# First block of a two-block transformer kernel: all rows of x scaled before they are turned, and the latents taken over whole rows of h

## The chip, the cores and the metric

The kernel runs on one core of a Trainium2 chip. Its engines are TensorE (PE in the rows; PEld is its weight load), VectorE (DVE), ScalarE (ACT), GpSimd (POOL) and SyncE (SP, which here only issues transfers). The metric is the device time of one execution in microseconds (us), lower is better.

## The reference, cut to what matters

The whole program is two transformer blocks on 1024 tokens of width 1024. The change touches the first steps of the first block alone:

```python
mod = jax.nn.silu(c) @ w_ada[l] + b_ada[l]
shift1, scale1, gate1, shift2, scale2, gate2 = jnp.split(mod, 6, axis=-1)
h = rms_norm(x, norm1_g[l]) * (1.0 + scale1[:, None, :]) + shift1[:, None, :]
z = h @ w_in[l]
c_q, c_kv, k_pe, dq, dk, dv = jnp.split(z, offsets, axis=-1)
```

`rms_norm` divides every row of x by its root mean square and multiplies by a gain. `c_q` and `c_kv`, 256 columns each, are the latents: four chunks of 128 columns. All that follows (queries, keys, attention, experts, the second block) comes after them and is the same in both kernels.

## The kernel before, in words

Engines run their own instruction lists, written by hand; an instruction waits on semaphores, and whatever stands behind it on its engine waits too. `diff_attention` begins with a stage that makes h and the latents. P is 128, T and D are 1024, `KD` = 8 chunks of the width, `NT` = 8 row tiles of x, `HALF` = 512, `HK` = 4.

**The modulation.** The 4 MB of `w_ada` for shift and scale come as sixteen transfers of 512 KB (`sec`): halves q = 0 and 1 of the columns, eight row groups t each. `add_section(q, t)` adds both parts of one into `acc` on VectorE (two instructions of 128x512; L1032 for t = 0, L1035 after). TensorE then sums over partitions by 16 matmuls with one moving column (`section(q)`, L474), and `columns(q)` makes four columns each of shift (`g.mod`) and of (1 + scale) times gain (`a_col`).

**x.** A row tile is squared and summed on ScalarE (`square`, L720), turned on TensorE by eight 128x128 transposes (`turn_x`, L459) into `ps`, and copied to `full` (`copy_x`, L730 on ScalarE, L1022 on VectorE). The roots of four tiles are made at once; their inverses become diagonals (L1017), which four matmuls with ones spread over all partitions (`spread_roots`, L465), and ScalarE copies them to `rbc`. Tiles 0 to 3 are done first, tiles 4 to 7 later, one turn after each of the first four blocks of latent matmuls.

**h.** For a chunk k and a span of tokens, `h_scaled` (VectorE, L1054) multiplies `full` by `a_col` and `rbc`; `h_leading` (ScalarE, L744) adds the shift and rounds to `h_t[0]`; `h_rest` (VectorE, L1060) makes the remainder `h_t[1]`. Spans are the first half of the tokens for k = 0 to 3, then the second half, then whole rows for k = 4 to 7 (`ORDER`).

**Latent weights.** Two transfers of 1 MB; `lat_w_leading` (ScalarE, L739) rounds a chunk, GpSimd makes the remainder (L293).

**Latents.** `three_passes` (L113) issues three matmuls of 128x512 for a chunk k, a latent chunk c and a half of the tokens: 192 in all. TensorE takes 48 on the first half with turns between, then 36 of the second half (c = 1, 2, 3), `section(1)`, the 12 for c = 0 (its bank `po` also holds the sums of the sections), and 96 for k = 4 to 7. Then `project` starts the query, key and value projections (output `ad_pj`, weights `ad_w`).

Of the kernel before, what the change touches and what calls it, by code (L numbers as in the profile page):

```python
# [15 lines left out]
P = 128  # L16
T = 1024
# [112 lines left out]
def diff_attention(nc, g, a, h_t, h_at, jobs):  # L130
# [12 lines left out]
    with ExitStack() as ctx:  # L143
# [13 lines left out]
                 "c_ready sq rt inv spread rb_done rb_copied x_turned x_copied rows_turned vec_ready "  # L157
# [4 lines left out]
         c_ready, sq, rt, inv, spread, rb_done, rb_copied, x_turned, x_copied, rows_turned,  # L162
# [53 lines left out]
        rbc = nc.alloc_sbuf_tensor_at("m_rbc", [P, T], F32, offset=v_at)  # L216
# [12 lines left out]
        diag = [narrow_rows[:, j // 2, j % 2 * P:(j % 2 + 1) * P] for j in range(4)]  # L229
        HK = KD // 2  # L230
        ORDER = [(k, hf) for hf in range(2) for k in range(HK)] + [(k, 2) for k in range(HK, KD)]
# [15 lines left out]

        def x_turn_at(n):
            if n < 4:
                return ps[:, n % 2, :].rearrange("p (a c) -> p a c", a=2)  # L250
            return ps[:, 1, :].rearrange("p (a c) -> p a c", a=2)
# [21 lines left out]
        with nc.Block(no_gpsimd_drain=True) as block:  # L273
# [54 lines left out]
            def _(sp):  # L328
# [58 lines left out]
                sp.wait_ge(spread, NT)  # L387
# [55 lines left out]
            def _(pe):  # L443
# [8 lines left out]
                def turn_x(n):  # L452
                    pe.wait_ge(x_in[n], 16)
                    if n >= 4:
                        pe.wait_ge(x_copied, n)
                    elif n >= 2:
                        pe.wait_ge(x_copied, n - 1)
                    for k in range(KD):
                        o = pe.transpose(x_turn_at(n)[:, k // HK, k % HK * P:(k % HK + 1) * P], x_rows[:, n, k * P:(k + 1) * P], g.ident[:])  # L459
                    o.then_inc(x_turned, 1)  # L460

                def spread_roots(b):
                    pe.wait_ge(spread, 4 * b + 4)
                    for j in range(4):
                        o = pe.matmul((pj[:], pss[:, halves[1]])[b][:, j * P:(j + 1) * P], g.ones[:], diag[j], start=True, stop=True)  # L465
# [3680 lines left out]
```

## Time and profile before

| What | us |
|---|---|
| median of 3 runs | 2505.71 (2505.2 to 2509.43) |
| the profiled execution's own time | 2508.09 |
| span of the profiled execution | 2506.4 |
| around the span | 1.69 |
| mean granted clock of TensorE | 0.963 of full |

The page gives busy time of each engine in the span; a timeline lists instructions in order, neighbours of one kind merged, with the start, the length to the end of the last one, and in brackets how long the engine was idle before and what ended it. The first merged matmul of a row may start while the one before still drains. A granted clock of 1.00 is 2.4 GHz and of 0.50 is 1.2 GHz.

### The profile page before, as it was taken

What the parts mean: (1) busy time and instruction counts of PE and PEld (TensorE: products, weight loads), DVE (VectorE), ACT (ScalarE), POOL (GpSimd) and SP (SyncE); (2) the same over time, 40 slices, a digit from 0 to 9 for tenths busy, and PEclk for the clock granted to TensorE, in tenths of its full rate; (3) what the DMA queues carried; (4) which work ended last, traced back from release to release, by engine and by line L of the source; (5) the groups of instructions that cost most, each with busy time, mean ns of one, the idle gap of its engine ahead of it and who ended that gap; (6) DMA issues with size and microseconds to landing.
All of it is one profiled execution on the core that took longest, in us unless ns stands there. A gap on an engine that the chain in (4) does not pass through costs nothing. (4 is left out here: it accounts for less than half of the span.)

```text
span 2506.4 us, 31726 instructions
## 1 busy us (share of the span) xinstructions
PE 2315.1 (92%) x10602; PEld 1865.9 (74%) x10602; DVE 1826.0 (73%) x2210; ACT 1279.8 (51%) x1723; POOL 523.9 (21%) x482
## 2 busy tenths in 40 slices
PE   6989997988887699999999689999999999999997
PEld 5767765777665588888888568887877888887886
DVE  6588885666676799999999775454357666664988
ACT  4366664566522588888888551111653333333444
POOL 1662000885010111111110200000024233223000
PEclk8999997999898799999999799999999999999999
DMA  7352121339365899999999844333323223237442
GB/s 255 90 159 55 44 91 44 96 109 328 120 207 183 312 412 411 412 411 412 412 412 411 348 157 138 121 113 132 96 68 92 75 78 98 75 126 258 154 143 110
DMA packets 238062, 486.64 MB, mean 194 GB/s; under 512 B 21635, under 2 KB 127568, under 8 KB 237202
## 3 DMA queue, kind: packets, MB, share of 16 engines
q1 hardware_dynamic: 204194, 365.71, 40.7%
q0 software_dynamic: 27440, 98.62, 11.7%
q10 hardware_dynamic: 6336, 21.11, 2.1%
q8 instruction: 55, 0.90, 0.1%
q14 instruction: 37, 0.30, 0.0%
HBM read 403.30 MB, written 76.56 MB: 191 GB/s over the span
## 5 line engine op out<-in xcount | busy, mean ns | idle before, releaser
L2490 ACT ACTIVATE e_w<-e_raw 128x1024 fp32r<-128x1024 f32 x384 | 406.7, 1062 | 121.0 <-PE e_pgu L113 59.0
L2426 DVE TENSOR_TENSOR e_w<-e_raw,e_w 128x1024 fp32r<-128x1024 f32 x384 | 450.9, 1222 | 16.5 <-ACT e_w L2490 10.4
L113 PE MATMUL e_pgu<-e_w,e_xt 128*128 128x512 f32 x1536 | 360.7, 395 | 4.2 <-DVE e_xt L2434 4.2
L113 PEld LDWEIGHTS e_pgu<-e_w,e_xt 128*128 128x128 f32 x1536 | 288.2, 189 | 64.2 <-DVE e_xt L2434 2.8
L113 PE MATMUL s_ps<-h,s_w 128*128 128x512 f32 x1152 | 266.8, 392 | 3.8 <-DVE h L2866 3.8
L113 PEld LDWEIGHTS s_ps<-h,s_w 128*128 128x128 f32 x1152 | 215.7, 188 | 50.2 <-DVE h L2866 5.1
L113 PE MATMUL w_ps<-w_out,w_ring 128*128 128x512 f32 x1056 | 244.1, 390 | 2.2 <-DVE w_ring L3658 2.2
L113 PEld LDWEIGHTS w_ps<-w_out,w_ring 128*128 128x128 f32 x1056 | 198.2, 188 | 45.0 <-DVE w_out L3665 3.0
L113 PE MATMUL w_ps<-w_out 128*128 128x512 f32 x924 | 211.7, 392 | 2.7 <-DVE w_out L3852 2.6
L113 PEld LDWEIGHTS w_ps<-w_out 128*128 128x128 f32 x924 | 174.5, 189 | 39.8 <-DVE w_out L3850 3.0
L113 PE MATMUL w_ps<-y,w_ring 128*128 128x512 f32 x816 | 196.0, 398 | 4.3 <-ACT w_h L3424 3.0
L113 PEld LDWEIGHTS w_ps<-y,w_ring 128*128 128x128 f32 x816 | 154.2, 189 | 42.0 <-ACT w_h L3424 3.2
L113 PE MATMUL e_py<-e_w,e_att 128*128 128x512 f32 x768 | 182.7, 394 | 1.6 <-DVE e_att L2443 1.6
L113 PEld LDWEIGHTS e_py<-e_w,e_att 128*128 128x128 f32 x768 | 142.0, 188 | 29.9 <-issue 1.9
L113 PE MATMUL ad_pj<-h,ad_w 128*128 128x512 f32 (+1 forms) x552 | 136.1, 401 | 3.2 <-DVE ad_w L893 3.2
L113 PEld LDWEIGHTS ad_pj<-h,ad_w 128*128 128x128 f32 (+1 forms) x552 | 99.2, 183 | 36.5 <-issue 7.7
L3431 ACT ACTIVATE w_ring<-w_h 128x512 fp32r<-128x512 f32 x80 | 50.3, 631 | 143.6 <-PE w_ps L113 132.7
L2357 POOL COPY e_idx<-rows 128x1 uint32 x30 | 32.1, 1068 | 431.5 <-PE e_px L2369 431.5
L3658 DVE TENSOR_TENSOR w_ring<-w_raw,w_ring 128x512 fp32r<-128x512 f32 x76 | 88.3, 1189 | 17.6 <-ACT w_ring L3431 17.6
L113 PE MATMUL w_ps<-w_out,y 128*128 128x512 f32 x384 | 94.0, 405 | 6.5 <-DVE w_out L3640 6.3
L3233 POOL DMA_DIRECT2D ffn_rows<-w_act x24 | 13.6, 567 | 409.3 <-DVE w_act L3704 241.9
L687 ACT ACTIVATE ad_e<-ad_ps,ad_nm 128x1024 f32<-128x1024 f32 x64 | 71.4, 1116 | 44.1 <-DVE ad_nm L980 40.9
(481 smaller groups left out, 4078.3 us busy)
## 6 DMA issues: line engine op xcount, KB each, us to landing
e_raw<-in_w_expert_gate_dram SPq DMA_DIRECT2D x128, 512.0 KB, 12.5
e_raw<-in_w_expert_up_dram SPq DMA_DIRECT2D x128, 512.0 KB, 11.9
e_raw<-in_w_expert_down_dram SPq DMA_DIRECT2D x128, 512.0 KB, 12.3
w_raw<-in_ffn_w_gate_up_dram SPq DMA_DIRECT2D x48, 512.0 KB, 6.1
y_rows<-am_zrow SPq DMA_DIRECT2D x4, 4352.0 KB, 33.5
y_rows<-e_yo ACTq DMA_DIRECT2D x32, 512.0 KB, 6.7
section_rows<-in_ada_w_dram POOLq DMA_DIRECT2D x32, 512.0 KB, 3.9
raw_rows<-in_w_ada_dram POOLq DMA_DIRECT2D x24, 512.0 KB, 3.9
```

The source lines that it names most:

```text
L113: o = pe.matmul(out, stat[i], mov[j], start=start and n == 0, stop=stop and n == 2)
L687: act.activation(e0[b][:] if m == 0 else e1[:], ps[:, m, :], ACT.Exp, bias=nm[:, b, m:m + 1], scale=scale, accum_out=sm[:, b, m:m + 1]).th ...
L2357: pool.tensor_copy(idx[b][:], g.rows[:, ds(2 * i + b, 1)]).then_inc(idx_ready, 1)
L2426: dve.tensor_tensor(w[1][:, slot % CUT], raw[:, slot], w[0][:, slot % CUT].bitcast(F32), ALU.subtract).then_inc(low, 1)
L2490: act.activation(w[0][:, slot % CUT], raw[:, slot], ACT.Copy).then_inc(high, 1)
L3233: pool.dma_start(g.a_dram[ds(f, 1)].squeeze(0)[:, cols], act_rows[:, b, cols]).then_inc(a_out[b], 16)
L3431: act.activation(ring[0][:, to], src, ACT.Copy).then_inc(high, 1)
L3658: dve.tensor_tensor(ring[1][:, to], src, ring[0][:, to].bitcast(F32), ALU.subtract).then_inc(low, 1)
```

## The change

All eight tiles of x are loaded ahead of the modulation rows. Each tile gets a root of its own (`square_root`, one column) and a reciprocal of its own (`inverse`); ScalarE then scales the tile in place (`scale_x`), and only then TensorE turns it and VectorE copies it, all eight copies. Diagonals, spreading and `rbc` are gone. Scaling by `a_col` and adding the shift become one VectorE instruction without a second tensor (`modulate`), `h_leading` becomes a plain copy, `h_rest` a subtraction. The latents run over both halves of the tokens at each chunk k; the first-half sections are added between and after the copies, the second-half sections between the chunks of h. The diff, cut to its core:

```diff
-        ORDER = [(k, hf) for hf in range(2) for k in range(HK)] + [(k, 2) for k in range(HK, KD)]
+        ORDER = [(0, 0), (0, 1)] + [(k, 2) for k in range(1, KD)]
...
                 def load_section(q, t):
                     if q:
-                        sp.wait_ge(sq, t + 1)
                         sp.wait_ge(x_turned, t + 1)
...
-                for n in range(4):
+                for n in range(NT):
                     sp.dma_start(x_rows[:, n, :], x_v[n]).then_inc(x_in[n], 16)
-                for t in range(KD):
+                for t in range(4):
                     load_section(0, t)
...
                 load_lat_w(0)
-                for n in range(4, NT):
-                    sp.dma_start(x_rows[:, n, :], x_v[n]).then_inc(x_in[n], 16)
-                for t in range(4):
+                for t in range(4, KD):
+                    load_section(0, t)
+                for t in range(KD):
                     load_section(1, t)
                 load_lat_w(1)
-                for t in range(4, KD):
-                    load_section(1, t)
...
                 def turn_x(n):
-                    pe.wait_ge(x_in[n], 16)
-                    if n >= 4:
-                        pe.wait_ge(x_copied, n)
-                    elif n >= 2:
+                    pe.wait_ge(unit_done, n + 1)
+                    if n >= 2:
                         pe.wait_ge(x_copied, n - 1)
...
-                    pe.wait_ge(rb_copied, 1)
-                    pe.wait_ge(vec_ready, 1)
-                    pe.wait_ge(x_copied, 4)
-                    for k in range(HK):
+                    pe.wait_ge(mod_ready, 1)
+                    for k in range(HK - 1):
                         pe.wait_ge(lw_low, k + 1)
-                        pe.wait_ge(h_low, ORDER.index((k, 0)) + 1)
-                        for c in range(4):
-                            latent(k, c, 0)
-                        turn_x(4 + k)
-                    spread_roots(1)
...
+                        for hf in range(2):
+                            pe.wait_ge(h_low, ORDER.index((k, 2 if k else hf)) + 1)
+                            for c in range(hf, 4):
+                                latent(k, c, hf)
+                    pe.wait_ge(lw_low, HK)
+                    pe.wait_ge(h_low, ORDER.index((HK - 1, 2)) + 1)
+                    for c in (2, 3):
+                        for hf in range(2):
+                            latent(HK - 1, c, hf)
                     section(1)
+                    latent(HK - 1, 0, 0)
+                    for hf in range(2):
+                        latent(HK - 1, 1, hf)
                     pe.wait_ge(mod_ready, 3)
...
+                def square_root(n):
+                    act.wait_ge(sq, n + 1)
+                    act.activation(root[:, n:n + 1], ssx[:, n:n + 1], ACT.Sqrt, bias=g.eps[:], scale=1.0 / D).then_inc(rt, 1)
+
+                def scale_x(n):
+                    act.wait_ge(inv, n + 1)
+                    act.activation(x_rows[:, n, :], x_rows[:, n, :], ACT.Copy, scale=rstd[:, n:n + 1]).then_inc(unit_done, 1)
...
+                square_root(0)
+                for n in range(NT):
+                    if n < NT - 1:
+                        square(n + 1)
+                        square_root(n + 1)
+                    scale_x(n)
                 lat_w_leading(0)
                 lat_w_leading(1)
                 h_leading(0)
+                h_leading(1)
...
+                def modulate(j):
+                    k, part = ORDER[j][0], spans[ORDER[j][1]]
+                    dve.tensor_scalar(full[:, k, part], full[:, k, part], g.a_col[:, k:k + 1], g.mod[:, 0, k:k + 1], ALU.mult, ALU.add).then_inc(affine, 1)
...
-                for t in range(3):
-                    add_section(0, t)
-                inverses(0)
-                for t in range(3, KD):
-                    add_section(0, t)
...
+                inverse(0)
+                for n in range(4):
+                    inverse(n + 1)
+                    copy_x(n)
+                for n in range(4, 7):
+                    add_section(0, n - 4)
+                    inverse(n + 1)
+                    copy_x(n)
+                for t in range(3, 5):
+                    add_section(0, t)
+                copy_x(7)
...
+                for t in range(5, KD):
+                    add_section(0, t)
+                columns(0)
```

How the lists read, at three places. **ScalarE, from the first square on**, before: `ad_e` is scratch, `m_x` the rows of x, `m_little` the small columns (sums, roots, inverses), `m_full` the turned x.

```order
L720 ACTIVATE ad_e,m_little<-m_x 128x1024 [waits m_x_in0,m_rows_clear]
L720 ACTIVATE ad_e,m_little<-m_x 128x1024 [waits m_sq,m_x_in1]
L730 ACTIVATE m_full<-ad_ps 128x8x128 [waits m_x_copied,m_x_turned]
L720 ACTIVATE ad_e,m_little<-m_x 128x1024 [waits m_sq,m_x_in2]
L730 ACTIVATE m_full<-ad_ps 128x8x128 [waits m_x_copied,m_x_turned]
```

And now, the same place; this group of three repeats up to tile 7, and the weight copies of the latents stand behind it:

```order
L700 ACTIVATE ad_e,m_little<-m_x 128x1024 [waits m_x_in0,m_rows_clear]
L704 ACT_TABLE_LOAD
L704 ACTIVATE m_little<-m_little,eps 128x1 [waits m_sq]
L700 ACTIVATE ad_e,m_little<-m_x 128x1024 [waits m_sq,m_x_in1]
L704 ACTIVATE m_little<-m_little,eps 128x1 [waits m_sq]
L708 ACTIVATE m_x<-m_x,m_little 128x1024 [waits m_inv]
```

The copies of turned x have left ScalarE; a root and a scaling of each tile have come, with a wait for VectorE's reciprocal.

**VectorE, between the first copies and the first columns**, before (from the fourth section row on; `m_sec_66` is the first half of the sections):

```order
L1017 TENSOR_SCALAR ad_narrow_rows<-ident,m_little 128x128 x3
L1035 SCALAR_TENSOR_TENSOR m_acc<-m_sec_66,cond,m_acc 128x512 [waits m_part,m_sec_in3]
L1035 SCALAR_TENSOR_TENSOR m_acc<-m_sec_66,cond,m_acc 128x512 [waits m_part]
L1035 SCALAR_TENSOR_TENSOR m_acc<-m_sec_66,cond,m_acc 128x512 [waits m_part,m_sec_in4]
L1035 SCALAR_TENSOR_TENSOR m_acc<-m_sec_66,cond,m_acc 128x512 [waits m_part]
```

Now, from the fourth copy of turned x on (L971 is the reciprocal of one tile):

```order
L975 COPY m_full<-ad_ps 128x8x128 [waits m_x_turned]
L984 TENSOR_SCALAR m_acc<-m_sec_66,cond 128x512 [waits m_sec_in0,m_c_ready]
L984 TENSOR_SCALAR m_acc<-m_sec_66,cond 128x512
L971 RECIPROCAL m_little<-m_little 128x1 [waits m_rt]
L975 COPY m_full<-ad_ps 128x8x128 [waits m_x_turned]
L987 SCALAR_TENSOR_TENSOR m_acc<-m_sec_66,cond,m_acc 128x512 [waits m_part,m_sec_in1]
L987 SCALAR_TENSOR_TENSOR m_acc<-m_sec_66,cond,m_acc 128x512 [waits m_part]
L971 RECIPROCAL m_little<-m_little 128x1 [waits m_rt]
```

The first section row now stands behind four copies, and eight copies stand ahead of `columns(0)` where none stood.

**TensorE, between the first half of the latents and the next ones**, before (`m_lat_w_71` and `_72` are the rounded latent weights and their remainder):

```order
L459 MATMUL ad_ps<-ident,m_x 128x128 [waits m_x_copied,m_x_in7]
L459 MATMUL ad_ps<-ident,m_x 128x128 x7
L465 MATMUL ad_ptr<-ad_narrow_rows,ones 128x128 [waits m_spread]
L465 MATMUL ad_ptr<-ad_narrow_rows,ones 128x128 x3
L113 MATMUL ad_ptr<-h_0,m_lat_w_71 128x512 [waits m_h_low,m_rb_copied,m_x_copied]
```

And now, where the first half of chunk 0 passes into the second (`m_lat_w_70` and `_71` are now the two parts of the weights):

```order
L113 MATMUL ad_ps<-h_0,m_lat_w_70 128x512
L113 MATMUL ad_ps<-h_0,m_lat_w_71 128x512
L113 MATMUL ad_ps<-h_1,m_lat_w_70 128x512
L113 MATMUL ad_ptr<-h_0,m_lat_w_70 128x512 [waits m_h_low]
L113 MATMUL ad_ptr<-h_0,m_lat_w_71 128x512
```

Turns, spreading and their waits are gone from between the latents; the next matmuls wait for the remainder of h alone.

## Rows read from the trace of the kernel before

**Rows 1.** The page: busy time of each engine, with its share of the span.

```profile
PE 2315.1 (92%) x10602; PEld 1865.9 (74%) x10602; DVE 1826.0 (73%) x2210; ACT 1279.8 (51%) x1723; POOL 523.9 (21%) x482
```

**Rows 2.** A window: busy PE, PEld, DVE, ACT, POOL; granted clock, transfer share, GB/s.

```profile
10.00:20.00 10.00, 5.32 (x32) 4.75 (x31) 5.56 (x13) 8.45 (x12) 0.00 (x0) 0.96 1.04 393
```

**Rows 3.** Timeline of TensorE, first 130 us: start, length, instruction, idle before.

```profile
25.74 3.57 PE L474 MATMUL ad_po<-ones,m_acc 128*128 128x1 f32 x16 [1.02 <-DVE m_acc L1035]
...
32.18 1.62 PE L113 MATMUL ad_pj<-h,m_lat_w 128*128 128x512 f32 x3 [2.87 <-DVE h L1060]
...
36.94 1.04 PE L459 MATMUL ad_ps<-ident,m_x 128*128 128x128 f32 x8
...
53.84 4.42 PE L113 MATMUL ad_ptr<-h,m_lat_w 128*128 128x512 f32 x12 [3.79 <-DVE h L1060]
...
64.27 1.95 PE L474 MATMUL ad_po<-ones,m_acc 128*128 128x1 f32 x16 [0.53 <-DVE m_acc L1035]
66.47 4.61 PE L113 MATMUL ad_po<-h,m_lat_w 128*128 128x512 f32 x12 [0.26 <-DVE mod L1043]
70.92 0.85 PE L113 MATMUL ad_pj<-h,m_lat_w 128*128 128x512 f32 x3
...
92.72 5.76 PE L113 MATMUL ad_pj<-h,ad_w 128*128 128x512 f32 x24
```

**Rows 4.** Timeline of VectorE, first 130 us.

```profile
14.02 0.88 DVE L1032 TENSOR_SCALAR m_acc<-m_sec,cond 128x512 f32<-128x512 f32 x2 [12.62 <-DMA m_sec<-in_w_ada_dram]
...
18.98 6.71 DVE L1035 SCALAR_TENSOR_TENSOR m_acc<-m_sec,cond,m_acc 128x512 f32<-128x512 f32 x10
25.60 0.42 DVE L1095 COPY vcol<-ad_ptr 128x256 f32<-128x256 f32 x1
29.35 0.17 DVE L1043 TENSOR_TENSOR mod<-ad_po,vcol 128x8 f32<-128x8 f32 x1 [3.33 <-PE ad_po L474]
...
29.75 1.42 DVE L1054 SCALAR_TENSOR_TENSOR m_full<-m_full,a_col,m_rbc 128x512 f32<-128x512 f32 x2
...
31.95 1.77 DVE L1054 SCALAR_TENSOR_TENSOR m_full<-m_full,a_col,m_rbc 128x512 f32<-128x512 f32 x1
...
38.01 1.23 DVE L1022 COPY m_full<-ad_ps 128x1024 f32<-128x1024 f32 x1 [3.62 <-PE ad_ps L459]
...
57.80 6.42 DVE L1035 SCALAR_TENSOR_TENSOR m_acc<-m_sec,cond,m_acc 128x512 f32<-128x512 f32 x8
...
84.75 1.43 DVE L893 TENSOR_TENSOR ad_w<-ad_raw_w,ad_w 128x512 fp32r<-128x512 f32 x2 [5.01 <-ACT ad_w L647]
```

**Rows 5.** Timeline of GpSimd: a remainder of latent weights.

```profile
31.85 1.32 POOL L293 TENSOR_TENSOR m_lat_w<-m_lat_raw_w,m_lat_w 128x512 fp32r<-128x512 f32 x1 [2.58 <-ACT m_lat_w L739]
```

**Rows 6.** Timeline of ScalarE: the first square of x.

```profile
8.76 1.06 ACT L720 ACTIVATE ad_e<-m_x 128x1024 f32<-128x1024 f32 x1 [3.82 <-DMA m_x<-in_x_dram]
```

**Rows 7.** Timeline of ScalarE in the second block: squares, roots and scalings of rows.

```profile
1428.07 1.06 ACT L2743 ACTIVATE s_t<-x_rows 128x1024 f32<-128x1024 f32 x1 [3.01 <-DVE x_rows L2847]
...
1430.54 0.29 ACT L2745 ACTIVATE s_ss<-s_ss,eps 128x1 f32<-128x1 f32 x1
...
1442.58 1.13 ACT L2757 ACTIVATE h_room<-x_rows,s_ss 128x1024 f32<-128x1024 f32 x1
1443.62 1.04 ACT L2751 ACTIVATE s_t<-x_rows 128x1024 f32<-128x1024 f32 x1
...
1444.98 1.13 ACT L2757 ACTIVATE h_room<-x_rows,s_ss 128x1024 f32<-128x1024 f32 x1
```

**Rows 8.** VectorE by line and shape: a one-tensor multiply at 1024 wide (second block).

```profile
L2890 DVE TENSOR_SCALAR s_t<-s_u,vcol 128x1024 f32<-128x1024 f32 x8 | 6.0, 748 | 0.0
```

**Rows 9.** Transposes of x at 8 to 11 and at 13 to 16 us (ns least, median, most).

```profile
L459 PE MATMUL ad_ps<-ident,m_x x11: 420/421/447, 8.8 to 11.0; 128*128 128x128 f32 x11
L459 PE MATMUL ad_ps<-ident,m_x x12: 272/273/300, 12.8 to 14.9; 128*128 128x128 f32 x12
```

**Rows 10.** A window of 1 us, columns as in Rows 2.

```profile
19.00:20.00 1.00, 0.88 (x4) 0.89 (x5) 1.00 (x3) 0.00 (x0) 0.00 (x0) 0.62 1.05 389
```

More of the change, by code:

```diff
@@ L452, in turn_x @@
                 def turn_x(n):
-                    pe.wait_ge(x_in[n], 16)
-                    if n >= 4:
-                        pe.wait_ge(x_copied, n)
-                    elif n >= 2:
+                    pe.wait_ge(unit_done, n + 1)
+                    if n >= 2:
                         pe.wait_ge(x_copied, n - 1)
                     for k in range(KD):
-                        o = pe.transpose(x_turn_at(n)[:, k // HK, k % HK * P:(k % HK + 1) * P], x_rows[:, n, k * P:(k + 1) * P], g.ident[:])
+                        o = pe.transpose(ps[:, n % 2, k * P:(k + 1) * P], x_rows[:, n, k * P:(k + 1) * P], g.ident[:])
                     o.then_inc(x_turned, 1)
[L462 to L465, printed above, removed]
-                    o.then_inc(rb_done, 1)
                 def section(q):
@@ L591, in _ @@
                 pe.wait_ge(ident_in, 16)
-                for n in range(4):
+                for n in range(NT):
                     turn_x(n)
-                spread_roots(0)
                 pe.wait_ge(rows_in, 16 * 9)
@@ L765, in _ @@
                 square(0)
-                for n in range(3):
-                    square(n + 1)
-                    copy_x(n)
-                square_roots(0)
-                copy_x(3)
-                copy_roots(0)
+                square_root(0)
+                for n in range(NT):
+                    if n < NT - 1:
+                        square(n + 1)
+                        square_root(n + 1)
+                    scale_x(n)
                 lat_w_leading(0)
@@ L1005, in v_rest, with inverse @@
                     dve.tensor_tensor(v[1][:], ptr[:], v[0][:].bitcast(F32), ALU.subtract).then_inc(v_low, 1)
-                def inverses(b):
-                    four = slice(4 * b, 4 * b + 4)
-                    dve.wait_ge(rt, b + 1)
-                    dve.reciprocal(rstd[:, four], root[:, four]).then_inc(inv, 1)
-                    dve.wait_ge(inv, b + 1)
-                    if b:
-                        dve.wait_ge(rb_done, b)
-                    else:
-                        dve.wait_ge(ident_in, 16)
-                    for j in range(4):
-                        dve.tensor_scalar(diag[j], g.ident[:], rstd[:, 4 * b + j:4 * b + j + 1], None, ALU.mult).then_inc(spread, 1)
+                def inverse(n):
+                    dve.wait_ge(rt, n + 1)
+                    dve.reciprocal(rstd[:, n:n + 1], root[:, n:n + 1]).then_inc(inv, 1)
                 def copy_x(n):
                     dve.wait_ge(x_turned, n + 1)
-                    dve.wait_ge(x_copied, n)
-                    dve.tensor_copy(full[:, :, n * P:(n + 1) * P].rearrange("p (a k) q -> p a k q", a=2),
-                                    x_turn_at(n).rearrange("p a (k q) -> p a k q", q=P)).then_inc(x_copied, 1)
+                    dve.tensor_copy(full[:, :, n * P:(n + 1) * P], ps[:, n % 2, :].rearrange("p (k q) -> p k q", q=P)).then_inc(x_copied, 1)
                 def add_section(q, t):
@@ L1128, in _ @@
                 columns(1)
-                h_scaled(8)
-                for j in range(8, len(ORDER)):
+                modulate(5)
+                for j in range(5, len(ORDER)):
                     if j + 1 < len(ORDER):
-                        h_scaled(j + 1)
+                        modulate(j + 1)
                     h_rest(j)
```

111 lines of the change are left out of this document (29 added, 82 removed).

## Prediction

> **What bounds the kernel now.** I read the page first: TensorE is busy 92% of the span [rows 1], so time is won or lost where TensorE waits or runs at the low clock. The change touches only what comes before the first `project` matmul, which starts at 92.72 us [rows 3]; from there on the instructions of both kernels are the same. So the question is one number: at what time does that matmul start now? I then read the timeline of TensorE up to there. The reader is to see three things in it: the first latent matmul starts at 32.18; between it and 92.72 lie 60.5 us, in which the 192 latent matmuls need only 43.6 (the last 96 run from 70.92 to 92.72 without a break, 0.227 us each); and before 32.18 TensorE has little to do, since it waits for transfers and for VectorE. In that early stretch the transfers are full (393 GB/s in the window of 10 to 20 us, share 1.04) [rows 2].
>
> Is TensorE what the next stage waits for, and not the weights of `project`? Their remainder is made by VectorE at 84.75 to 86.2 [rows 4], 6.5 us before 92.72. In the new kernel the weights still follow the last `h_rest`, which comes long before the last 96 matmuls end; I cost them at nothing. If that cover went, the wait would be what exceeds 6.5 us.
>
> **After the first latent matmul: what is removed.** Before, 32.18 to 53.84 takes 21.66 us for 48 matmuls (10.90 at 0.227) at a cold start: the first 12 take 4.76 (32.18 to 36.94) where 12 at the high clock need 2.72, so 2.04 are the clock. The rest, 21.66 - 10.90 - 2.04 = 8.72, are four turns, the spreading and the wait of 3.79 [rows 3]. All of it goes, since turning is done earlier and there is nothing to spread. The wait of 3.79 also cost a second cold start: 36 matmuls from 53.84 to 63.74 (64.27 less its idle 0.53) take 9.90 for 8.17, so 1.73. Gain: 10.45 us. The third cold stretch, behind `section(1)` (12 matmuls in 4.45 from 66.47 to 70.92, 1.73 too much), stays: `section(1)` stands between latents as before, and the matmuls behind it meet the same state. From its first latent to `project` the new kernel then needs 60.54 - 10.45 = 50.1 us.
>
> One wait may grow: `section(1)` now needs all eight second-half section rows, with the remainders of chunks 0 to 3 mixed in. On VectorE, from the first remainder on: half a remainder 0.66, three of full width at two halves each 4.0, three full modulations at 0.67 (0.748 long [rows 8], less the 0.09 by which neighbours overlap: 18.98 + 6.71 against 25.60), two section starts 0.88, fourteen section adds at 0.66 (ten in 6.62), a wait for ScalarE of 0.4, which is how long a rounding there outlasts the modulation beside it: 17.2. Beside it GpSimd makes three remainders of latent weights. What that costs VectorE is seen twice: one L1054 took 1.77 at 31.95 beside a GpSimd instruction and 0.71 without (two in 1.42 at 29.75); eight adds took 6.42 at 57.80 where 5.37 were due. So 1.06 each [rows 4, 5], 3.2 in all: 20.4 us. TensorE needs 75 matmuls and the cold start, 17.0 + 2.04 = 19.1. The wait is 1.2 where before it was 0.53 + 0.26 [rows 3]: 0.4 more. Stage: 50.5.
>
> **Before the first latent matmul: what is added.** Now every tile must pass ScalarE twice, be turned, be copied by VectorE, and `columns(0)` stands behind that.
>
> 1. ScalarE. The first square starts at 8.76 as before [rows 6]; the same transfer stands first. The next instruction needs another function table; in the second block the same sequence runs square at 1428.07, table, root at 1430.54 [rows 7], and the next square may start 0.21 later: 2.68. Second square at 11.44. A square with its root takes 1.36 up to the scaling (1443.62 to 1444.98), and one tile after the other 2.40 (1442.58 to 1444.98) [rows 7]. The scaling of tile 0 starts at 12.8, that of tile 3 at 20.0 and ends at 21.1. Tiles land faster than that: 512 KB at 393 GB/s are 1.3 us.
> 2. Turn of tile 3: 1.04 at the high clock [rows 3], so VectorE's copy starts at 22.2.
> 3. From there VectorE has no more pauses worth the name: five copies at 1.14 (1.23 long) are 5.7, two section starts 0.88, fourteen adds 9.3, the copy of the small rows and three reciprocals 0.8 together (0.42 for the first [rows 4], the others by the 0.17 of the small ones there), about 0.4 for the turn of tile 4. Sum 17.1, to 39.3. The rows of sections are there by then: the first landed at 14.02 [rows 4]; four more tiles, 2.1 MB at 393 GB/s, make it 19.4, and it is wanted at 23.4.
> 4. GpSimd's first two remainders start when ScalarE has scaled the last tile, some 10 us before this stretch ends, in the midst of section adds: 2 x 1.06 = 2.1, to 41.4. Before, these two ran at a time when VectorE stood still.
> 5. `section(0)` on a TensorE that has been idle: 3.6 from its start to the first column (25.74 to 29.35) [rows 3, 4], to 45.0; columns 0.40, to 45.4.
> 6. From the columns to the first latent matmul 2.43 before (29.75 to 32.18). The first product is now a one-tensor instruction, 0.44 (two in 0.88) in place of 0.71: 2.16, to 47.6.
>
> So the latents start 15.4 us later, and the stage behind is 10.0 us shorter: 98.1 against 92.72, **5.4 us later**. The profiled execution took 2508.09 (span 2506.4 and 1.7 around it); its own sum is 2513.5. It stands 2.4 above the median of the runs, 2505.71, so for the median I forecast 2511.1, 0.21% more. A measurement of this kernel can tell about 0.2%, 5.0 us: the forecast lies on that edge.
>
> **Costs that no row shows.** The modulation with two columns has no row: it lies between the 0.44 of the one-column form and the 0.71 of L1054, up to 0.3 on the path; I take 0.44, since both read one tensor. Scaling by a column has one (1.13). The turns may run at the low clock: eight took 1.04 at 36.94, and at 420 ns each against 272 before the clock rose [rows 9] they would take some 0.9 more; this delays the copy of tile 3 by 0.9 and, as VectorE then waits at later tiles too, up to 1.8 in all. GpSimd's instructions cost from 0 (should they fall on copies out of PSUM, where no row shows a loss) to 1.06; I take 1.06, the two rows for section adds and products being nearest. With the low end, VectorE's chains shorten by 2.1 ahead of the latents, and the 1.2 us wait at `section(1)` goes.
>
> **One rule weighed.** The trace shows transposes going from 421 to 273 ns between 8.8 and 13 us with nothing but transposes on TensorE before [rows 9], so here they raised the clock. The Trainium skill, "TensorE: Matmul & The Clock Gate", Part 4, says the high clock does not engage for transposes, as they do not count as busy time. By that rule the clock would stay low through all eight turns. This case's rows disagree, but those transposes came back to back, and now each eight are followed by a pause; so the case stays as a rival.
>
> **Rivals.**
> - *Low clock in all turns.* 1.8 more, as bounded above: 7.2 later, 2512.9. For it: pauses of 0.5 to 1.4 us in every 2.4. Against: rows 9. Chance 0.2.
> - *GpSimd costs VectorE little.* 2.1 ahead of the latents and 1.2 at `section(1)` fall away: 2.1 later, 2507.8. For it: the copies among the adds. Against: both rows that show the meeting. Chance 0.17.
> - *Not slower: the high clock holds.* If eight evenly spread turns keep the clock high up to `section(0)`, that takes 1.95 (64.27) in place of 3.6, the first 12 latents lose their 2.04, and if it also holds behind `section(1)`, 1.73 more: 5.4 together, 2505.7, no change. It decides from the point where TensorE's pause ahead of `section(0)` is shorter than the one after the first turns before, in which the clock fell: the transposes end at about 15 and the granted clock is 0.62 on average between 19 and 20 [rows 9, 10]. The pause will be some 8 us (last turn near 33, section near 41), which speaks against it. Chance 0.06.
> - *ScalarE and VectorE hold each other up.* `inverse` stands behind section adds, and those wait for transfers; the margin is 23.4 - 19.4 = 4 us. Should the section rows land 4 us beyond that margin, the reciprocals, scalings, turns and copies behind them come as much later: 4 more, 2515. Chance 0.07.
>
> **How the numbers follow.** The likeliest, 0.45: 4 to 7 us later, 2511.1. The rest, 0.05, is something downstream that I don't see. Slower by over 0.2%: half of the likeliest, all of the low clock and of the hold-up, 0.50. Within 0.2%: the other half, GpSimd without cost, the held clock: 0.45. Faster: 0.05. Leaving out the held clock below and the far end of the hold-up above, the range is 2506.7 to 2515.
>
> **What would show it.** In the profile of the changed kernel: squares of x 2.4 us apart on ScalarE from about 11.4; VectorE without pauses from about 22 to 41; L113 starting first at 47 to 48; no transposes of x behind it; one cold start less; `project` starting at 97 to 99. The prediction is wrong if the first latent starts well before 46 or after 50, if TensorE pauses between the chunks 1 to 7, or if `project` starts 5 us later and the whole time doesn't follow.

## The result, and the profile after

The changed kernel takes 2513.18 us (median of 8 runs, 2508.27 to 2515.12), the kernel before 2506.07 beside it (8 runs, 2501.23 to 2509.56): ratio 1.0023, 95% interval 1.0012 to 1.0034. A second comparison (11 and 15 runs) gave 1.0028, 1.0019 to 1.0037. The forecast was 2511.1, slower by 0.21%. The profiled execution took 2513.81, its span 2512.0.

TensorE's timeline of the changed kernel, up to `project` (start, length, instruction, idle before; L447 turns a tile of x, L456 is `section`, L113 the latents). The rows answer to [rows 3].

```profile
13.94 1.94 PE L447 MATMUL ad_ps<-ident,m_x 128*128 128x128 f32 x8 [13.94 <-ACT m_x L708]
...
21.07 1.88 PE L447 MATMUL ad_ps<-ident,m_x 128*128 128x128 f32 x8 [1.31 <-ACT m_x L708]
...
26.31 1.09 PE L447 MATMUL ad_ps<-ident,m_x 128*128 128x128 f32 x8 [1.20 <-ACT m_x L708]
...
31.51 1.97 PE L447 MATMUL ad_ps<-ident,m_x 128*128 128x128 f32 x8 [0.55 <-ACT m_x L708]
...
42.37 3.57 PE L456 MATMUL ad_po<-ones,m_acc 128*128 128x1 f32 x16 [8.46 <-DVE m_acc L987]
48.45 1.62 PE L113 MATMUL ad_pj<-h,m_lat_w 128*128 128x512 f32 x3 [2.52 <-DVE h L1008]
...
52.90 0.85 PE L113 MATMUL ad_ptr<-h,m_lat_w 128*128 128x512 f32 x3
...
68.01 1.95 PE L456 MATMUL ad_po<-ones,m_acc 128*128 128x1 f32 x16 [0.65 <-DVE m_acc L987]
69.82 0.94 PE L113 MATMUL ad_pj<-h,m_lat_w 128*128 128x512 f32 x3
...
71.97 2.88 PE L113 MATMUL ad_po<-h,m_lat_w 128*128 128x512 f32 x12
...
96.46 3.89 PE L113 MATMUL ad_pj<-h,ad_w 128*128 128x512 f32 x16
```

The first latent starts at 48.45 (forecast 47.6), and from there to `project` it takes 48.0 (forecast 50.5; 60.5 before). So `project` starts 3.74 us later than before, not 5.4. Of the eight turns five take 1.8 to 2.0, one 1.63 and two 1.09: the clock rises and falls among them, as these windows show (columns as in [rows 2]):

```profile
22.00:23.00 1.00, 0.95 (x5) 0.55 (x3) 0.01 (x1) 0.97 (x3) 0.00 (x0) 0.50 1.11 358
26.00:27.00 1.00, 0.69 (x6) 0.69 (x7) 1.00 (x3) 1.00 (x2) 0.00 (x0) 1.00 1.05 387
42.00:46.00 4.00, 3.57 (x16) 3.48 (x16) 0.34 (x2) 0.00 (x0) 0.00 (x0) 0.50 1.04 399
...
67.00:76.00 9.00, 8.36 (x45) 6.95 (x44) 6.49 (x9) 3.75 (x5) 3.10 (x2) 1.00 0.01 2
```

In the last one the clock is 1.00 all through, where the kernel before had a cold stretch behind `section(1)` [rows 3]. (Ahead of 17.8 us the profile has no record of the clock and shows 1.00, although the first two turns took 1.94 and 1.82; there the length of the turns is the better sign.) ScalarE's and VectorE's timelines, which answer to [rows 4, 6]:

```profile
8.64 1.06 ACT L700 ACTIVATE ad_e<-m_x 128x1024 f32<-128x1024 f32 x1 [3.73 <-DMA m_x<-in_x_dram]
...
11.30 1.04 ACT L700 ACTIVATE ad_e<-m_x 128x1024 f32<-128x1024 f32 x1
...
19.88 1.13 ACT L708 ACTIVATE m_x<-m_x,m_little 128x1024 f32<-128x1024 f32 x1
```

```profile
22.99 1.23 DVE L975 COPY m_full<-ad_ps 128x1024 f32<-128x1024 f32 x1 [1.90 <-PE ad_ps L447]
...
31.00 1.22 DVE L975 COPY m_full<-ad_ps 128x1024 f32<-128x1024 f32 x1 [0.72 <-PE ad_ps L447]
32.14 4.73 DVE L987 SCALAR_TENSOR_TENSOR m_acc<-m_sec,cond,m_acc 128x512 f32<-128x512 f32 x4
...
38.26 4.05 DVE L987 SCALAR_TENSOR_TENSOR m_acc<-m_sec,cond,m_acc 128x512 f32<-128x512 f32 x6
45.97 0.17 DVE L995 TENSOR_TENSOR mod<-ad_po,vcol 128x8 f32<-128x8 f32 x1 [3.66 <-PE ad_po L456]
...
48.82 1.77 DVE L1003 TENSOR_SCALAR m_full<-m_full,a_col,mod 128x1024 f32<-128x1024 f32 x1
...
58.35 0.80 DVE L1003 TENSOR_SCALAR m_full<-m_full,a_col,mod 128x1024 f32<-128x1024 f32 x1
```

The second square is at 11.30 and tile 3 is scaled by 21.0, as forecast. Four adds take 4.73 where the six alone need 4.05: this is where GpSimd's first two remainders run (32.07 to 35.00):

```profile
32.07 2.93 POOL L286 TENSOR_TENSOR m_lat_w<-m_lat_raw_w,m_lat_w 128x512 fp32r<-128x512 f32 x2 [31.51 <-ACT m_lat_w L712]
```

### The profile page after: what moved, and what is told of

It reads as the page before. It is cut to its first block and busy times, and to the rows that moved or that the text cites. A ratio compares the mean times of both kernels' runs of the same rounds, so it can differ in the third digit from the quotient of the medians.

```text
span 2512.0 us, 31668 instructions
## 1 busy us (share of the span) xinstructions
PE 2314.1 (92%) x10586; PEld 1864.3 (74%) x10586; DVE 1828.9 (73%) x2208; ACT 1281.4 (51%) x1726; POOL 522.1 (21%) x482
## 5 line engine op out<-in xcount | busy, mean ns | idle before, releaser
L113 PE MATMUL e_pgu<-e_w,e_xt 128*128 128x512 f32 x1536 | 360.4, 394 | 4.2 <-DVE e_xt L2381 4.2
L113 PEld LDWEIGHTS e_pgu<-e_w,e_xt 128*128 128x128 f32 x1536 | 287.7, 189 | 64.5 <-DVE e_xt L2381 2.8
L113 PE MATMUL s_ps<-h,s_w 128*128 128x512 f32 x1152 | 266.6, 391 | 3.9 <-DVE h L2813 3.9
L113 PEld LDWEIGHTS s_ps<-h,s_w 128*128 128x128 f32 x1152 | 215.4, 188 | 50.4 <-DVE h L2813 5.2
L113 PE MATMUL w_ps<-w_out,w_ring 128*128 128x512 f32 x1056 | 245.5, 392 | 1.9 <-DVE w_ring L3605 1.9
L113 PEld LDWEIGHTS w_ps<-w_out,w_ring 128*128 128x128 f32 x1056 | 199.3, 189 | 45.0 <-DVE w_out L3612 2.3
L113 PE MATMUL w_ps<-w_out 128*128 128x512 f32 x924 | 211.5, 391 | 2.9 <-DVE w_out L3799 2.8
L113 PEld LDWEIGHTS w_ps<-w_out 128*128 128x128 f32 x924 | 174.3, 189 | 39.9 <-DVE w_out L3797 3.2
L113 PE MATMUL w_ps<-y,w_ring 128*128 128x512 f32 x816 | 195.9, 398 | 3.3 <-ACT w_h L3371 3.0
L113 PEld LDWEIGHTS w_ps<-y,w_ring 128*128 128x128 f32 x816 | 154.1, 189 | 41.1 <-ACT w_h L3371 3.2
L113 PE MATMUL e_py<-e_w,e_att 128*128 128x512 f32 x768 | 182.6, 393 | 1.6 <-DVE e_att L2390 1.6
L113 PEld LDWEIGHTS e_py<-e_w,e_att 128*128 128x128 f32 x768 | 141.9, 188 | 30.0 <-issue 1.9
L113 PE MATMUL ad_pj<-h,ad_w 128*128 128x512 f32 (+1 forms) x552 | 137.4, 403 | 2.2 <-DVE ad_w L855 2.2
L113 PEld LDWEIGHTS ad_pj<-h,ad_w 128*128 128x128 f32 (+1 forms) x552 | 100.0, 185 | 36.3 <-issue 8.0
L3605 DVE TENSOR_TENSOR w_ring<-w_raw,w_ring 128x512 fp32r<-128x512 f32 x76 | 88.3, 1189 | 18.6 <-ACT w_ring L3378 18.6
L113 PE MATMUL w_ps<-w_out,y 128*128 128x512 f32 x384 | 93.9, 404 | 6.5 <-DVE w_out L3587 6.3
```

The source lines that it names most:

```text
L113: o = pe.matmul(out, stat[i], mov[j], start=start and n == 0, stop=stop and n == 2)
L3605: dve.tensor_tensor(ring[1][:, to], src, ring[0][:, to].bitcast(F32), ALU.subtract).then_inc(low, 1)
```

## The experiments

Unless a median is given, an experiment is one execution with its profile; the place read first is the start of `project` (92.72 before, 96.46 changed). The first tile of x does not always land at the same time: the first turn starts at 13.8 to 14.1 in some executions of the changed order (13.94 in the one above) and at 13.4 to 13.5 in others, and the chain behind it shifts along. So a difference of less than 0.6 us between two edits is not read as an effect, and where an edit's execution began early, the text says so.

**Both kernels again, unchanged.**

> The kernel before, unchanged, once more. The question is whether the places beyond the first project matmul (which stood at 92.72 us, with the scores at 133.84, the last attention output at 781.5 and the experts at 839.2) are reached at the same times in another execution. If the first stage alone sets the difference of the two kernels, this run and the changed kernel differ by the same 2 to 4 us at each of these places; if the 1.9 us by which the difference grew behind the first stage (3.74 us at project, 5.6 at the end) is chance of one execution, these places scatter by 1 to 3 us between the two executions of one kernel.

> The changed kernel, unchanged, once more. If its first stage is the same from execution to execution: first latent matmul at 48.45 us and project at 96.46, both within 0.5. If the clock behind section(1) (1.00 in the first execution) is a matter of chance, the 12 latents behind it may now take up to 1.73 us longer and project starts at 98.2. The wait of TensorE's sequencer of 3.4 us in the second block (none in the kernel before) appears again if it belongs to the change, and not if it is chance.

> The changed kernel, unchanged, timed in more rounds. The difference at project is 3.74 us in each of two executions of it, 0.15%; the first comparison gave 0.23% with an interval from 0.12 to 0.34. If the start of project is all that the change does, the ratio comes out near 1.0015, and the first comparison lay high by chance; if the change also costs some 2 us behind project, it comes out near 1.0023 again.

`project` starts at 92.75 in the kernel before, at 96.46 and 96.67 in the changed one: the first stage repeats to 0.2 us. The whole executions scatter by more (2503.85 and 2508.09 for the kernel before). The clock behind `section(1)` is 1.00 in all three executions of the changed kernel; the wait for TensorE's sequencer of 3.4 us stands in both kernels (in the kernel before ahead of 430 us), so it is not of the change. The timed ratio, 1.0028, is above what 3.74 us give (0.15%), and its interval leaves that out: some 3 us are lost behind `project`. The last experiment finds them.

**GpSimd held back until the section adds are done.**

```diff
+                pool.wait_ge(part, 2 * KD)
                 for k in range(KD):
                     pool.wait_ge(lw_high, k + 1)
```

> The changed kernel with GpSimd's first two remainders of latent weights held back until VectorE has finished the adds for section(0). If GpSimd beside VectorE costs the adds 1.06 us for each remainder (four adds took 4.73 where 2.65 were due), the section adds end 2.1 us earlier: section(0) starts at 40.3 instead of 42.4, the first latent at 46.3 instead of 48.45, project at 94.4, unless the two modulations meet the moved remainders. Rival, that GpSimd cost VectorE nothing there and the adds waited for something else: section(0) stays at 42.4. Rival, that the remainders now hold up the second-half modulations: first latent at 46.3 but a wait of TensorE of 1 us or more appears ahead of section(1).

`section(0)` starts at 40.15, the first latent at 46.24, `project` at 94.44: 2.2, 2.2 and 2.0 earlier, of which 0.2 are an earlier start of this execution (the seventh copy began at 30.79, not 31.00). VectorE's row says why:

```profile
31.93 2.73 DVE L988 SCALAR_TENSOR_TENSOR m_acc<-m_sec,cond,m_acc 128x512 f32<-128x512 f32 x4
```

2.73 in place of 4.73, so 2.0 for both. The meeting costs VectorE 1.0 us for each remainder, where the prediction took 1.06. (The whole execution, 2515.73, was not shorter; one execution can't show 2 us.)

**ScalarE copies tiles 6 and 7.** A `copy_x` on ScalarE behind the scalings takes the last two copies from VectorE:

```diff
+                copy_x(6)
                 lat_w_leading(0)
                 lat_w_leading(1)
+                copy_x(7)
...
-                    copy_x(n)
+                    if n < 6:
+                        copy_x(n)
...
-                copy_x(7)
```

> The changed kernel with ScalarE, which is idle from 32.5 us, making the copies of tiles 6 and 7 out of PSUM in place of VectorE. If VectorE's throughput sets the start of section(0), as the prediction has it (no pauses from copy 3 on), two copies of 1.14 us leave its chain: section(0) at 40.1 instead of 42.4, first latent at 46.2. Rival, that the chain is set by ScalarE and TensorE (scalings and turns of the last tiles): section(0) stays at 42.4 or moves by less than 0.5.

`section(0)` at 39.22, first latent at 45.31, `project` at 93.33: 3.1 earlier, more than the two copies. The copies were 2.28, and VectorE's wait of 0.72 for the turn of tile 6 is gone with them. In its place VectorE waits 1.03 for the turn of the small rows (L577), but while GpSimd runs (32.82 to 35.31), and so it loses only 1.0 to GpSimd, not 2.0: 2.28 + 0.72 - 1.03 + 1.0 = 3.0, and this execution began 0.16 early. What VectorE has to do sets this stretch, but for such waits.

**Matmuls that keep TensorE busy ahead of `section(0)`** (they write into `pj`, which the latents overwrite; the rows list two instructions for each, 88 for 44).

```diff
+                for j in range(44):
+                    pe.matmul(pj[:, j % 4 * P:(j % 4 + 1) * P], g.ident[:], g.ident[:], start=True, stop=True)
                 section(0)
```

> The changed kernel with 44 added 128 by 128 matmuls ahead of section(0), in TensorE's pause of 8.5 us; their result is overwritten, so the output is the same. If the low clock of section(0) (3.57 us, where 1.95 is the high one) comes of that pause, section(0) now takes 1.95 and the first 12 latents lose their cold start as far as the further pause of 2.5 us lets them: first latent at 46.8 and project 1.6 to 3.6 us earlier than 96.46. If the clock does not follow such work, section(0) stays at 3.57 and nothing moves. If the added matmuls outlast the pause, section(0) starts late by the excess.

```profile
33.37 10.67 PE L580 MATMUL ad_pj<-ident 128*128 128x128 f32 x88
43.88 1.84 PE L456 MATMUL ad_po<-ones,m_acc 128*128 128x1 f32 x16
48.24 1.44 PE L113 MATMUL ad_pj<-h,m_lat_w 128*128 128x512 f32 x3 [2.52 <-DVE h L1010]
```

They outlast the pause, but `section(0)` takes 1.84: the pause had cost 1.7. The clock stays at 1.00 to 48 and then falls, behind the pause of 2.5 us that follows `section(0)`: the latents start cold all the same, and `project` moves by 0.2 alone (96.27).

**What makes the cold stretch behind `section(1)`?** Three edits: in the changed kernel, the nine latents that stand behind `section(1)` once moved ahead of it, and once behind the twelve that need its columns; in the kernel before, the latents of chunk 3, second half, moved behind it.

```diff
-                    section(1)
                     latent(HK - 1, 0, 0)
                     for hf in range(2):
                         latent(HK - 1, 1, hf)
+                    section(1)
                     pe.wait_ge(mod_ready, 3)
```

> The changed kernel with the nine latent matmuls that stood behind section(1) (three groups with first-half weights) moved ahead of it, so that TensorE waits for the columns right behind section(1), as in the kernel before. If that pause drops the clock, as it did there (12 latents in 4.45 us where 2.72 were due), the idle of about 0.26 us returns and so does the cold stretch of 1.73: project at 98.2 to 98.5. If the clock fell there by chance, or for another reason than the pause: project at 96.5 to 96.8. VectorE's own times stay as they are, since the order on it does not change.

```diff
                     section(1)
-                    latent(HK - 1, 0, 0)
-                    for hf in range(2):
-                        latent(HK - 1, 1, hf)
                     pe.wait_ge(mod_ready, 3)
                     for k in range(HK):
                         latent(k, 0, 1)
+                    latent(HK - 1, 0, 0)
+                    for hf in range(2):
+                        latent(HK - 1, 1, hf)
```

> The changed kernel with the nine latent matmuls behind section(1) moved behind the twelve that need its columns, so that TensorE has both pauses, one ahead of section(1) (0.65 us before) and one of about 0.26 behind it, as in the kernel before; neither pause alone dropped the clock. If both together make the cold stretch behind section(1), the granted clock falls to 0.50 there, the twelve latents take 4.4 us in place of 2.9, and project starts 1.7 to 2.0 us later, at 98.2 to 98.5. If the clock stays at 1.00, project starts at 96.7, and the fall in the kernel before has another cause, such as the lower clock that TensorE had 10 us earlier.

```diff
-                    for c in (1, 2, 3):
+                    for c in (1, 2):
...
                     section(1)
+                    for k in range(HK):
+                        latent(k, 3, 1)
```

> The kernel before with the latents of chunk 3, second half of the section, moved behind section(1), so that TensorE does not pause there for the columns (idle 0.26 us before the 12 latents, which took 4.45). If the pause makes the cold stretch, it goes: project at 90.7 to 91.0 instead of 92.72. If the clock falls behind section(1) for another reason, or by chance, project stays within 0.5 of 92.72.

The twelve latents behind the columns, with the nine moved ahead, and then with the nine moved behind:

```profile
72.70 3.01 PE L113 MATMUL ad_po<-h,m_lat_w 128*128 128x512 f32 x12 [0.26 <-DVE mod L995]
```

```profile
67.46 1.95 PE L456 MATMUL ad_po<-ones,m_acc 128*128 128x1 f32 x16
69.67 4.61 PE L113 MATMUL ad_po<-h,m_lat_w 128*128 128x512 f32 x12 [0.26 <-DVE mod L995]
```

With the nine ahead, the pause of 0.26 is back and the clock stays at 1.00. `project` at 98.09 seems to hit what the pause theory expected, but by other terms: a longer first cold stretch, the pause, and a wait of 0.48 for h. With the nine behind, the same pause is back, but now the clock falls to 0.50 and the twelve take 4.61, just as in the kernel before; from the first latent to `project` it takes 50.0 in place of 48.0. (The pause ahead of `section(1)` that this edit was to have did not come: the row of the sums at 67.46 has no bracket.) So the same sums, the same pause and the same twelve matmuls were followed by the high clock once and by the low one once:

```profile
70.00:77.00 7.00, 6.26 (x36) 5.11 (x35) 4.04 (x6) 3.05 (x4) 1.61 (x1) 1.00 0.00 0
```

```profile
71.00:73.00 2.00, 2.00 (x6) 1.54 (x6) 1.60 (x3) 2.00 (x3) 0.65 (x1) 0.50 0.00 0
```

The third edit missed: the matmuls moved away had covered VectorE's adds, so TensorE waited 3.31 us ahead of `section(1)`, ran at 0.50 from 64 to 74, and `project` came at 97.85, 5.1 later than before. Counted over all executions, these edits and those below: with a pause of 0.26 and the twelve behind the sums, the clock fell in three of four (both executions of the kernel before and the edit with the nine behind; not in the one with the nine ahead); with nine latents directly behind the sums it stayed in eight of nine and fell in the fastest kernel. A pause of 0.5 to 0.7 ahead of the sums stands in executions of both kinds. The rival that the expectation names, a low clock some 10 us earlier, doesn't decide either: the fastest kernel had been at 0.98 to 1.00 since 36 us when the clock fell. So these runs don't show that the order around `section(1)` makes the difference, and what does stays open.

**The edits together.** GpSimd behind the adds, ScalarE's two copies, 28 added matmuls:

```diff
+                pool.wait_ge(part, 2 * KD)
                 for k in range(KD):
                     pool.wait_ge(lw_high, k + 1)
...
+                for j in range(28):
+                    pe.matmul(pj[:, j % 4 * P:(j % 4 + 1) * P], g.ident[:], g.ident[:], start=True, stop=True)
                 section(0)
...
+                copy_x(6)
                 lat_w_leading(0)
                 lat_w_leading(1)
+                copy_x(7)
```

> The changed kernel with three edits at once: GpSimd's first two remainders behind the section adds, ScalarE copying tiles 6 and 7, and 28 added matmuls in TensorE's pause ahead of section(0) (fewer, since the pause shrinks; their result is overwritten). By the theory that VectorE's chain, the two meetings with GpSimd and the cold section(0) are what the first latent waits for: 2.1 + 2.3 + 1.6 = 6.0 us earlier, first latent at 42.5, project at 90.5 or, if the first 12 latents start at the high clock too, 88.5; the whole time 2 to 4 us below the kernel before (ratio 0.9984 to 0.9992), 8 below the changed one. Rival, that ScalarE's scalings and the turns of the last tiles come next: the first latent not before 45, project at 93, no difference from the kernel before.

First latent at 43.80, `project` at 92.15, ratio 0.9999 (0.9990 to 1.0008): level with the kernel before. The added matmuls ended 1.7 us after VectorE's adds, and the first twelve latents, behind a pause as long as before, were cold again. Next, 19 matmuls ahead of `section(0)`, ten behind it, and three modulations on ScalarE:

```diff
                 section(0)
+                for j in range(10):
+                    pe.matmul(pj[:, j % 4 * P:(j % 4 + 1) * P], g.ident[:], g.ident[:], start=True, stop=True)
...
                 lat_w_leading(2)
+                modulate_x(2)
                 h_leading(2)
                 lat_w_leading(3)
+                modulate_x(3)
                 h_leading(3)
+                modulate_x(4)
```

> The kernel with three edits (GpSimd behind the section adds, ScalarE copying tiles 6 and 7, added matmuls), taken further: 19 added matmuls ahead of section(0) instead of 28, which outlasted VectorE's adds by 1.6 us; 10 more in the pause of 2.5 us behind it, at whose end the clock fell; and ScalarE makes three of the second to fourth modulations, two of which took VectorE 1.77 us beside GpSimd instead of 0.80. Expected: section(0) at 38.0 at the high clock, first latent at 42.3 and without a cold start, no wait at section(1) over 1 us, project at 88.3 to 89.5, 3 to 4 us before the kernel before: ratio 0.9982 to 0.9988. If VectorE's section adds still end as late as 61 us, TensorE waits 2 us ahead of section(1) and may lose the clock there: project at 91 to 92.5, ratio 0.9993 to 1.

```profile
41.27 2.48 PE L584 MATMUL ad_pj<-ident 128*128 128x128 f32 x20
43.93 0.93 PE L113 MATMUL ad_pj<-h,m_lat_w 128*128 128x512 f32 x3 [0.18 <-DVE h L1030]
...
64.03 2.77 PE L113 MATMUL ad_ptr<-h,m_lat_w 128*128 128x512 f32 x6
```

2500.14 us (median of 5 runs) against 2507.34, ratio 0.9965 (0.9952 to 0.9979): faster than both kernels. The latents start warm, but the first only at 43.93: tile 7 was turned at 32.20 in place of 31.32 in the kernel with three edits, 0.6 of it because the first tile of x landed later in this execution. And the clock fell for 3.4 us behind `section(1)` (63.65 to 67.07), with a pause of only 0.07 ahead of it and none behind. So `project` came at 91.32, later than the 88.3 to 89.5 expected; it is 1.4 earlier than before and explains 0.06% of the 0.35. The profiled execution was the slowest of the five (2503.74), so where the rest comes from isn't shown.

**Eight added matmuls that move nothing in the first stage.**

```diff
+                for j in range(8):
+                    pe.matmul(pj[:, j % 4 * P:(j % 4 + 1) * P], g.ident[:], g.ident[:], start=True, stop=True)
                 section(0)
```

> The changed kernel with eight added 128 by 128 matmuls at the start of TensorE's pause of 8.5 us ahead of section(0); their result is overwritten, and they end some 6 us before section(0) can start. They can't move the first stage: section(0) at 42.4 in 3.57, project at 96.5. Theory: the part of the loss that arises behind project comes from one packet of the queue that carries instructions. In the three runs of the changed order that were looked at for it (this kernel twice, and the one with ScalarE's copies) it lies 1 to 3 us behind the start of the transposes of h in the attention output, in the midst of the store of h, which then takes 4.5 to 4.9 us to land instead of 2.9, and TensorE waits 3.4 to 3.8 us for po_lt instead of 1.7. In the kernel before it lies at 0 to 1 and -1 to 0, and 28 and 44 added matmuls moved it to -10 and -17. So eight should move it some 3 us ahead, off the store: the store lands in 2.9, the wait for po_lt is 1.7, and the ratio is that of project alone, 1.0012 to 1.0018. Rival, that the loss behind project has nothing to do with it: the ratio stays at 1.0023 to 1.0028.

Ratio 1.0011 (1.0002 to 1.0020). `project` starts at 95.55 (the chain is some 0.9 earlier in this execution, 0.5 of it at the first square already, with 48.0 from the first latent as before), 2.83 later than in the kernel before: 0.11%. So no loss behind it is left that this interval can tell. The eight bring TensorE back to the 10602 matmul instructions of the kernel before [rows 1], where the changed kernel has 10586. The rows below list the transfers in the 5.5 us from 1 us behind the start of the transposes of h (attention output, the first two row tiles), in the second execution of the changed kernel and then with the eight matmuls (queue, packets, MB, share of 16 engines; last, the issue and its time to landing):

```profile
q10 hardware_dynamic: 287, 1.05, 48.0%
q8 instruction: 1, 0.02, 2.0%
...
h_rows<-po_hrow ACTq DMA_DIRECT2D x2, 512.0 KB, 4.9
```

```profile
q10 hardware_dynamic: 288, 1.05, 47.6%
q1 hardware_dynamic: 16, 0.07, 13.0%
...
h_rows<-po_hrow ACTq DMA_DIRECT2D x2, 512.0 KB, 2.9
```

One packet that carries instructions occupies one transfer engine for some 1.7 us (2.0% of 16 x 5.5), and the stores of h are done 2.0 later. VectorE waits for the first of them before it reuses the buffer (rows of the changed kernel's third execution and of the one with the eight matmuls), ScalarE's `po_lt` for VectorE, and TensorE for `po_lt`:

```profile
739.30 1.28 DVE L1909 SCALAR_TENSOR_TENSOR po_hrow<-po_x,po_rs,po_arow 128x1024 f32<-128x1024 f32 x1 [8.60 <-DMA h_rows<-po_hrow]
```

```profile
734.99 1.28 DVE L1911 SCALAR_TENSOR_TENSOR po_hrow<-po_x,po_rs,po_arow 128x1024 f32<-128x1024 f32 x1 [7.86 <-DMA h_rows<-po_hrow]
```

TensorE's wait is 3.8 us at the longest in the changed kernel, 1.7 with the eight matmuls, in the table of waits (us in all, times, longest):

```profile
PE po_ps L1722 <- ACT po_lt L1820: 4.5, 3, 3.8
```

```profile
PE po_ps L1724 <- ACT po_lt L1822: 2.4, 3, 1.7
```

The packet is in the store in all seven executions of the changed order without added matmuls (this kernel three times and four edits of it; store 4.3 to 4.9), and in none of the two of the kernel before and the four with added matmuls (2.8 to 2.9). From the first matmul of the attention output (L1678) to `r_pg` the changed kernel takes 149.4, 149.7 and 149.6, the kernel before 146.7 and 146.2, the one with eight matmuls 146.1: 3.1 us, the wait and what the clock loses behind it (granted 0.50 from 754 to 756 in the second execution of the changed kernel, 1.00 from 744 to 752 with the eight). The other edits fit: 149.4 to 150.3 in the four with the packet in the store, 146.4 to 146.7 in the three without. One case doesn't: the kernel before with its latents refilled has a store of 4.0, and 147.7, with the packet just ahead of the store. Nor is it shown how a packet of 0.9 to 1.7 us makes a store 1.4 to 2.0 us longer (a packet of 0.93 stood in a store of 4.9): that the packet is what does it is read from its place in 13 of 14 executions and from the time that came back when it was moved.

## Why the prediction was right, point by point

The time was right (2511.1 forecast, 2513.2 and 2513.8 measured), but in part by luck, by two errors of opposite sign: `project` came 1.7 us earlier than forecast, and 3.1 us that no step had were lost later. What the prediction had right in mechanism is the loss ahead of the first latent: VectorE's chain, with GpSimd's two instructions in it and a cold `section(0)` behind.

- *The weights of `project` cost nothing*: right; TensorE goes into `project` without a pause.
- *Gain behind the first latent, 10.45*: right in what it named; turns, spreading, wait and second cold start are gone. **The step that failed is "the third cold stretch, behind `section(1)`, stays", because the matmuls behind it "meet the same state".** They don't: nine latents now stand directly behind the sums, the clock stayed at 1.00 in all three executions of this kernel, and the 1.73 are saved. Why is not shown: with the pause put back behind the sums the twelve took 4.61 once and 3.01 the other time.
- *Wait at `section(1)`, 1.2*: it was 0.65. From the first latent to `section(1)` it took 19.6 (48.45 to 68.01), where the sum had 19.1 + 1.2 = 20.3 (its difference 20.4 - 19.1 is 1.3, not 1.2): 0.7 less, partly since the first twelve took 4.45, not 4.76. With the 1.73 these are the 2.5 between 50.5 and 48.0; the pause of 0.26 was out of the sum already. In the second execution the twelve took 5.25, TensorE had no wait, and `section(1)` started at 68.00 all the same: VectorE's adds set it, as the prediction had it.
- *ScalarE's pace, 2.40, second square at 11.44, tile 3 scaled at 21.1*: right (11.30, 21.0).
- *Turn of tile 3 at the high clock, 1.04*: mis-sized; it took 1.88. This is the rival of the low clock in part: five of eight turns took 1.8 to 2.0, and VectorE's copy came at 22.99, not 22.2. That is 0.8 of the 0.85 by which the first latent was late. The pause of 0.72 at the turn of tile 6 stands where the sum had 0.4 for that of tile 4, which came without one.
- *GpSimd, 2 x 1.06*: right, 2.0 when taken away (4.73 against 2.73). The Trainium skill ("SBUF — State Buffer", Who interferes with whom) says that VectorE's instructions with two operands in SBUF contend with GpSimd when it reads SBUF; the adds agree. One-tensor modulations, with no second operand, took 1.77 beside GpSimd and 0.80 without; this would fit what it says of the two-port modes, if they ran in one, which no row shows.
- *`section(0)` cold, 3.6*: right (3.57); that the pause makes it so is shown by the added matmuls.
- *From the columns to the first latent, 2.16*: right (46.37 to 48.45).
- *"From there on the instructions of both kernels are the same. So the question is one number"*: the instructions are, the time isn't, and the second sentence doesn't follow: 3.1 us were lost there. The program has eight matmuls fewer ahead of it (the spreading), and a packet with instructions falls elsewhere; with eight matmuls put back, the packet and the 3.1 us were gone from there.

The rule weighed, the Trainium skill's "TensorE: Matmul & The Clock Gate", Part 4, doesn't hold here as stated: the turn at 26.31, with only turns ahead of it on TensorE, took 1.09 us at a granted clock of 1.00. Nor did the prediction's reading of [rows 9] carry over to turns with pauses.

Why was the change a loss? It removed 12.5 us of turns, waits and cold clock behind the first latent and put 16.3 ahead of it, eight tiles each through ScalarE twice, TensorE and VectorE, on a chain where VectorE had no room. With two copies and GpSimd's two instructions off that chain, in the kernel with the three edits, VectorE's adds end at 37.78 in place of 42.31: some 4.3 of the 16.3 back, without the 0.2 by which that execution began early.

## What to carry to other kernels

Work moved out of TensorE's way ahead of the first matmul isn't free: price it on the engine that will be the chain there, with what its neighbour on GpSimd costs it. Don't forecast a clock that falls or stays from a pause alone where two runs of this case with the same pause came out both ways: give both a price, and a chance. And where a small edit moves the whole time by more than its own stage, compare the landing times of transfers far behind it, and look for packets of instructions among them, before it is called scatter.

## What was not expected of the hardware

- An instruction packet of 0.02 MB held one of 16 transfer engines for 0.9 to 1.7 us, and the 512 KB store around it landed in 4.3 to 4.9 us instead of 2.9. Eight matmuls added 700 us earlier moved it by 2 to 3 us in the program, 28 by some 12, and the whole time by 0.1 to 0.2%.
- The clock behind the one-column sums: it fell in both executions of the kernel before, and with the same pause of 0.26 behind the sums it fell in one edit of the changed kernel and stayed in another; without that pause it stayed in eight executions and fell in the fastest kernel. These runs don't settle what decides.
- A remainder of 128x512 on GpSimd costs VectorE 1.0 us (4.73 against 2.73 for four adds beside two of them), more than VectorE's own instruction of that size (0.71 [rows 4]).
